# Expert rows of U and V gathered by separate 4 KB transfers into rings of five and seven buffers, instead of one 8 KB transfer into a ring of six

**Profile.** How to read it: one execution, slowest core, us unless ns; L and a number is a source line. 1 busy time by engine, 2 the same in 40 slices (tenths; PEclk the granted TensorE clock), 3 DMA queues, 4 the chain that set the end, 5 groups by cost and what they waited for, 6 DMA issues and landing times.

```text
span 700.4 us, 7079 instructions; the slowest of 8 cores (684.5 to 700.4 us)
## 1 busy us (share of the span) xinstructions
PE 541.4 (77%) x2420; PEld 356.7 (51%) x2420; DVE 411.3 (59%) x872; ACT 295.7 (42%) x633; POOL 247.2 (35%) x176
## 2 busy tenths in 40 slices
PE   3898989999999856776775875975866857867565
PEld 3897889988889743332331432422422422422145
DVE  3957468543533466755746747647638647653357
ACT  5730645243225443344353533534434443543343
POOL 2997032032005823423333333432533335334211
PEclk9999999699999985899999998998999989989988
DMA  8842253141069876999999999999999999999980
GB/s 226 292 129 59 73 163 98 61 121 61 1 205 321 271 234 224 322 327 345 333 337 337 324 344 342 333 334 318 341 335 332 342 326 330 331 346 327 342 286 30
DMA packets 33206, 178.62 MB, mean 255 GB/s; under 512 B 3713, under 2 KB 10258, under 8 KB 13074
## 3 DMA queue, kind: packets, MB, share of 16 engines
q0 software_dynamic: 18432, 134.23, 57.0%
q1 hardware_dynamic: 14738, 43.94, 20.2%
HBM read 177.24 MB, written 0.52 MB: 254 GB/s over the span
## 4 chain that ended last, share of the span: by engine, by line
PE 39%; DMA 36%; DVE 14%; ACT 6%; issue 3%; POOL 0%; SPq 0%; DVEq 0%; ACTq 0%
DMA x_rows<-in_experts,x_expert 32%; PE ps L1593 10%; PE ps L916 8%; DVE x_rows L1488 4%; PE ps L925 4%; PE ps L1110 2%; PE ps L1643 2%; DMA big_raw<-in_xT 2%; PE ps L1098 2%; PE ps L1206 1%; DMA m_late_raw<-in_w_chunks 1%; PE ps L1064 1%; PE ps L1076 1%; ACT x_diag L1359 1%; DVE big L191 1%
## 5 line engine op out<-in xcount | busy, mean ns | idle before, releaser
L1593 PE MATMUL ps<-x_rows,x_diag 128*128 128x512 f32 x508 | 267.2, 655 | 109.8 <-ACT x_diag L1359 109.4
L1488 DVE CUSTOM_DVE_ANT_0 x_rows<-x_rows,xg 128x1024 f32<-128x1024 f32 x128 | 156.1, 1225 | 147.1 <-DMA x_rows<-in_experts,x_expert 146.5
L1317 POOL DMA_INDIRECT x_rows<-in_experts,x_expert x128 | 143.6, 1122 | 255.0 <-PE ps L1593 245.3
L1593 PEld LDWEIGHTS ps<-x_rows,x_diag 128*128 128x128 f32 x508 | 94.7, 205 | 237.3 <-ACT x_diag L1359 162.1
L1350 ACT ACTIVATE x_acts<-x_dots,s_norm 128x1 f32<-128x1 f32 x128 | 37.6, 294 | 221.7 <-DVE x_dots L1488 220.8
L916 PE MATMUL ps<-w_H,big 128*128 128x256 f32 x320 | 65.6, 300 | 0.0
L1565 PE MATMUL ps<-big,hT 128*128 128x256 f32 x168 | 55.1, 430 | 7.2 <-POOL big L191 7.0
L916 PEld LDWEIGHTS ps<-w_H,big 128*128 128x128 f32 x320 | 54.7, 206 | 0.7 <-issue 0.6
L1359 ACT ACTIVATE x_diag<-s_ident,x_weight 128x128 f32<-128x128 f32 x127 | 51.0, 401 | 4.2
L916 PE MATMUL ps<-w_L,big 128*128 128x256 f32 x160 | 47.4, 296 | 0.0
L1565 PEld LDWEIGHTS ps<-big,hT 128*128 128x128 f32 x168 | 30.5, 218 | 26.8 <-issue 19.7
(11 more groups left out here) (291 smaller groups left out, 845.1 us busy)
## 6 DMA issues: line engine op xcount, KB each, us to landing
w_L_raw<-in_w_chunks SPq DMA_DIRECT2D x13, 1024.0 KB, 7.7
big_raw<-in_w_chunks SPq DMA_DIRECT2D x8, 1024.0 KB, 10.8
big_raw<-in_xT SPq DMA_DIRECT2D x8, 512.0 KB, 12.5
big_raw<-in_x_before SPq DMA_DIRECT2D x6, 512.0 KB, 4.2
w_H_raw<-in_w_chunks SPq DMA_DIRECT2D x3, 1024.0 KB, 9.4
m_late_raw<-in_w_chunks SPq DMA_DIRECT2D x2, 1024.0 KB, 10.1
x_rows<-in_experts,x_expert POOLq DMA_INDIRECT x128, 13.6
m_k_raw<-in_w_chunks SPq DMA_DIRECT2D x1, 1024.0 KB, 10.5
```

Of the source, the lines that this page charges most:

```text
L1317: nc.gpsimd.indirect_dma_start(rows[i % RING][:], None, a["experts"], bass.IndirectOffsetOnAxis(ap=expert[:, i:i + 1], axis=0))\
L1488: V.tensor_tensor_reduce(out=u, in0=u, in1=xg[:], scale=1.0, scalar=0.0, op0=ALU.mult, op1=ALU.add, accum_out=dots[:, i:i + 1]).then_inc(m ...
L1593: last = mm(ps[:, 4 + half, :], diag[i % DIAG][:], rows[i % RING][:, D + half * BANK:D + (half + 1) * BANK], start=(i == 0), stop=(i == LA ...
```

**Timings so far.**

| what | value |
|---|---|
| time, median of 3 runs | 698.81 us (697.92 to 699.62) |
| span of the profiled execution, slowest core | 700.4 us |
| spans of the 8 cores | 684.5 to 700.4 us |
| gathers on GpSimd (L1317), 128 | 143.6 us busy, 1122 ns of one; 245.3 us idle on TensorE's L1593 |
| gather, from issue to landing, median | 13.6 us |
| dot products on VectorE (L1488), 128 | 156.1 us busy; 146.5 us idle on the gather |
| products with V on TensorE (L1593), 508 | 267.2 us busy |
| software queue (the gathers) | 18432 packets, 134.23 MB, 57.0% of 16 engines' span |
| chain that ended last | 32% of the span in the gathers, the largest entry |

**Task.**

```python
    def block(args):
        xb, ib, gb = args
        ub = jnp.take(u_table, ib, axis=0)
        a = jnp.einsum('td,thkd->thk', xb, ub).astype(jnp.float32)
        act = (jax.nn.gelu(a, approximate=False) * gb).astype(xb.dtype)
        vb = jnp.take(v_table, ib, axis=0)
        return jnp.einsum('thk,thkd->td', act, vb)
```

**Patch.** The host passes U and V as two tables. Each slot has two indirect transfers of 128 x 4 KB, issued one behind the other by GpSimd from the same indices: U into one of five buffers of 4 KB a partition, freed by the dot product (`dots_done`), V into one of seven, freed by TensorE (`rows_used`). The twelve small buffers take the room of the six large ones. The dot product waits for U alone, TensorE's product for V. The three scratch tiles of the end now lie in U buffers; the last loads on SyncE wait for both transfers of the last slot. To have enough semaphores, several that counted one event each are merged into others (left out below, with the lines that only rename them).

```diff
@@ -78,7 +78,7 @@
 W_RING = 3
 
 ROOT_BITS, ROOT_STEPS = float(0x5F3759DF), 3
-RING = 6
+U_RING, V_RING = 5, 7
 
 SUF_PP, SUF_PO, SUF_OP, SUF_HALF, SUF_ROW, SUF_ALL = range(6)
 
...
@@ -786,7 +788,7 @@
                 TT(kend_lo[t], k_s[:, t, 0:GK], kend_hi[t].bitcast(F32), ALU.subtract).then_inc(m["kend_lo"], 1)
 
             dve.wait_ge(m["intra_done"], GH)
-            dve.wait_ge(m["attn_zero"], 1)
+            dve.wait_ge(m["far_ready"], ATTN_ZERO)
             dve.wait_ge(m["const_in"], CONSTS)
             scores = ps[:, 4:6, :].rearrange("p b (i t q) -> p b i t q", i=GP, t=2)
             for n in range(NCHUNK):
...
@@ -1240,7 +1241,8 @@
         def sb(name, shape, dt=F32):
             return sc.enter_context(nc.sbuf_tensor(name, shape, dt))
 
-        rows = [sb(f"x_rows{i}", [P, 2 * D]) for i in range(RING)]
+        u_rows = [sb(f"x_u_rows{i}", [P, D]) for i in range(U_RING)]
+        v_rows = [sb(f"x_v_rows{i}", [P, D]) for i in range(V_RING)]
         g_ple, g_final = sb("x_g_ple", [P, D]), sb("x_g_final", [P, D])
 
         q_nat, qr = sb("x_q_nat", [P, 2 * P]), sb("x_qr", [P, 2, P])
...
@@ -1264,7 +1266,7 @@
         p_part = [t[:, 0:KP, :] for t in hT]
 
         LAST = SLOTS - 1
-        squares, opened, out = (rows[(LAST - 3 + i) % RING][:, 0:D] for i in range(3))
+        squares, opened, out = (u_rows[(LAST - 3 + i) % U_RING] for i in range(3))
         NC_ = D // CW
         GATE_BANKS = (2, 3, 6, 7)
 
...
@@ -1288,12 +1291,14 @@
                 sp.wait_ge(*done)
             sp.dma_start(embed[:, 0:KP * P], a["pT"]).then_inc(m["g_in"], 16)
 
-            sp.wait_ge(row_in[(LAST - 1) % RING], 16 * ((LAST - 1) // RING + 1))
+            sp.wait_ge(u_in[(LAST - 1) % U_RING], 16 * ((LAST - 1) // U_RING + 1))
             sp.dma_start(g_ple[:], a["g_ple"].partition_broadcast(P)).then_inc(m["g_in"], 16)
-            sp.wait_ge(row_in[LAST % RING], 16 * (LAST // RING + 1))
+            sp.wait_ge(u_in[LAST % U_RING], 16 * (LAST // U_RING + 1))
+            sp.wait_ge(v_in[LAST % V_RING], 16 * (LAST // V_RING + 1))
             for n in range(C_GATE + 2, C_END):
                 W.load(sp, n)
-            sp.dma_start(g_final[:], a["g_final"].partition_broadcast(P)).then_inc(m["final_in"], 16)
+            sp.wait_ge(m["g_in"], 32)
+            sp.dma_start(g_final[:], a["g_final"].partition_broadcast(P)).then_inc(m["g_in"], 16)
             for half in range(2):
                 cols = slice(half * BANK, (half + 1) * BANK)
                 sp.wait_ge(m["out_ready"], half + 1)
...
@@ -1311,12 +1316,15 @@
             for i in range(SLOTS):
                 if i % HALF == 0:
                     pool.wait_ge(m["expert_ready"], i // HALF + 1)
-                if i >= RING:
-
-                    pool.wait_ge(m["rows_used"], i - RING + 1)
-                nc.gpsimd.indirect_dma_start(rows[i % RING][:], None, a["experts"],
-                                             bass.IndirectOffsetOnAxis(ap=expert[:, i:i + 1], axis=0))\
-                    .then_inc(row_in[i % RING], 16)
+                at = bass.IndirectOffsetOnAxis(ap=expert[:, i:i + 1], axis=0)
+                if i >= U_RING:
+
+                    pool.wait_ge(m["dots_done"], i - U_RING + 1)
+                nc.gpsimd.indirect_dma_start(u_rows[i % U_RING][:], None, a["peer_u"], at).then_inc(u_in[i % U_RING], 16)
+                if i >= V_RING:
+
+                    pool.wait_ge(m["rows_used"], i - V_RING + 1)
+                nc.gpsimd.indirect_dma_start(v_rows[i % V_RING][:], None, a["peer_v"], at).then_inc(v_in[i % V_RING], 16)
             W.lo(pool, C_GATE + 2)
 
         def scalar(act):
...
@@ -1413,7 +1421,7 @@
         def vector(dve):
             V = nc.vector
             TT, TS = V.tensor_tensor, V.tensor_scalar
-            steps = Steps(dve, m["dve"])
+            steps = s["dve_steps"]
 
             def inverse_rms(i, parts):
 
...
@@ -1483,8 +1491,8 @@
 
             def dot(i):
 
-                dve.wait_ge(row_in[i % RING], 16 * (i // RING + 1))
-                u = rows[i % RING][:, 0:D]
+                dve.wait_ge(u_in[i % U_RING], 16 * (i // U_RING + 1))
+                u = u_rows[i % U_RING][:]
                 V.tensor_tensor_reduce(out=u, in0=u, in1=xg[:], scale=1.0, scalar=0.0, op0=ALU.mult, op1=ALU.add,
                                        accum_out=dots[:, i:i + 1]).then_inc(m["dots_done"], 1)
 
...
@@ -1518,7 +1526,8 @@
 
             for half in range(2):
                 cols = slice(half * BANK, (half + 1) * BANK)
-                v = rows[LAST % RING][:, D + half * BANK:D + (half + 1) * BANK]
+                v = v_rows[LAST % V_RING][:, cols]
+                dve.wait_ge(v_in[LAST % V_RING], 16 * (LAST // V_RING + 1))
                 dve.wait_ge(m["rows_used"] if half else m["half_used"], LAST if half else 1)
                 steps(TT(x1[:, cols], x1[:, cols], ps[:, 4 + half, :], ALU.add))
                 dve.wait_ge(m["weighed"], SLOTS)
...
@@ -1589,8 +1598,9 @@
             def add_v(i):
 
                 pe.wait_ge(m["diag_ready"], i + 1)
+                pe.wait_ge(v_in[i % V_RING], 16 * (i // V_RING + 1))
                 for half in range(2):
-                    last = mm(ps[:, 4 + half, :], diag[i % DIAG][:], rows[i % RING][:, D + half * BANK:D + (half + 1) * BANK],
+                    last = mm(ps[:, 4 + half, :], diag[i % DIAG][:], v_rows[i % V_RING][:, half * BANK:(half + 1) * BANK],
                               start=(i == 0), stop=(i == LAST - 1), skip_group_check=True)
                     if i == LAST - 1 and half == 0:
                         last.then_inc(m["half_used"], 1)
...
@@ -1790,7 +1800,8 @@
         "g_gla": a["g_gla_out"][0].reshape(GW),
         "g_peer": a["g_peer"][0], "g_ple": a["g_ple"][0], "g_final": a["g_final"],
         "keysT": np.ascontiguousarray(a["peer_sub_keys"][0].reshape(2 * PH, KEYS, P).transpose(2, 0, 1)),
-        "experts": np.concatenate([a["peer_u"][0], a["peer_v"][0]], axis=1),
+        "peer_u": a["peer_u"][0],
+        "peer_v": a["peer_v"][0],
     }
 
 
```

**Predicted.** The prediction took the DMA engines as the bound while gathers run, about 400 us for 128 slots. From 698.8 us it added 5 for smaller packets and took off 1.5 at the last slot: 702.3 us, range 692 to 715 us.

**After the run.** The kernel now needs 2.8% more time.

The changed kernel takes 719.48 us (719.05 to 720.25) against 699.21 us for the kernel before, run beside it on the same chip: a ratio of 1.0281, 95% interval 1.0261 to 1.0301, slower by 20.3 us. The forecast was 702.3 us in a range of 692 to 715 us. The side was right and the size was not.

A forecast was written before the change was run, and what follows sets the result against it.

The forecast's parts named there:

- The side: Whole kernel: slower by over 0.2% with chance 0.53, within 0.2% with 0.17, faster by over 0.2% with 0.3.
- The DMA engines bound the stage, and freeing U buffers earlier gains next to nothing: Gather stage: DMA engines busy 0.99, 128 slots about 400 us; earlier U buffers only keep a full queue full.
- The way to a faster kernel: Gather stage: free packets, seven V buffers lifting DMA share to 1.00 or above, about 693.5 us; faster given 0.3.
- The small packets cost 0 to 4% of 400 us, taken as 1.3%, 5 us: Gathers: packets halved to 4 KB and doubled in number slow the DMA engines, plus 5 us.
- GpSimd's second issue fits into its idle time: GpSimd, each slot: the second gather's issue, about 1.1 us, adds no time to the kernel.
- The last slot gives 1.5 us back: End of gathers: U lands about 1.5 us ahead of V, so the last dot product overlaps V's transfer, minus 1.5 us.

**Why the prediction had the side right and the size wrong.**

**The main cause.** Fetching U and V as two 4 KB rows makes the DMA engines, which bound the expert stage, take longer for the same bytes. The gathers' time on the 16 engines rose from 399.2 us (57.0% of 700.4) to 411.0 us (57.2% of 718.5), 11.8 of the 20.3 us. Nearly all of that is a price for each packet: at the median two packets of 4 KB took 2 x 159 = 318 ns where one of 8 KB took 309 ns, and a packet that only counts a transfer as done took 9 ns. Each engine has 1024 such pairs and 128 more counts, 9.2 + 1.2 = 10.4 us. The rest of the loss comes from U and V lying in two tables. On one chip the kernel took 722.35 us with two tables, and 713.53 us with U and V of an expert side by side in one, with all else of the change kept: 8.8 us. With two tables the engines run apart, so that some are idle while the gathers wait for the last of them.

The table adds up the packets' times between the first and the last packet of rows, divided by the 16 engines (us, mean of the 8 cores). The second and the last row are each from a chip of their own, the third and the fifth from one chip:

| kernel | gather stage | engines busy | idle |
|---|---|---|---|
| before: one 8 KB row, ring of six | 401.9 | 398.1 | 3.8 |
| two 4 KB rows, one table, ring of six | 416.4 | 411.8 | 4.6 |
| two 4 KB rows, one table, rings of five and seven | 414.7 | 411.1 | 3.6 |
| changed kernel, beside the kernel before | 420.3 | 410.5 | 9.8 |
| changed kernel, beside the one with one table | 423.4 | 413.5 | 9.8 |
| two 4 KB rows, two tables, ring of six | 426.4 | 409.6 | 16.8 |

So the change costs 12.4 us of busy time and 6.0 us of idle time, and the part behind the stage is 1.3 us shorter. Two tables instead of one cost 2.4 us busy and 6.2 us idle on the same chip. How far the engines run apart shows in the 16 counts of a gather, on the cores where all were recorded: from the first to the last count it took 1.4 to 1.8 us in the kernel before (median of a core's gathers), 3.6 to 4.4 us with one table and the new rings, and 5.3 to 7.1 us in the changed kernel.

**"The DMA engines bound the stage, and freeing U buffers earlier gains next to nothing": right for the bound, and right for the rings as long as the engines keep together.** VectorE's own busy time was unchanged (156.1 and 156.3 us), and its wait for gathers grew by 18.3 us. With one table the two ring schemes took 1.0174 (one ring of six) and 1.0179 (five and seven) times the kernel before. With two tables they took 1.0395 and 1.0281, and the engines' idle time was 16.8 and 9.8 us: there the new rings seem to take up some of it, but these two ran on different chips. Six and six buffers instead of five and seven gave 1.0299, no gain. The way to a faster kernel, a higher DMA share by more in flight, didn't come: the share of the stage fell from 0.99 to 0.97.

**"The small packets cost 0 to 4% of 400 us, taken as 1.3%, 5 us": the mis-sized term.** It measured 11.8 us, 3.0% of 399.2, within its bounds but more than twice the pick. The error lies in the loads from which it was read, two windows of the kernel before said to be mostly in 4 KB rows. The DMA view of these windows, 12 to 16 us and 20 to 24 us:

```profile
DMA packets 348, 1.30 MB, mean 326 GB/s; under 512 B 35, under 2 KB 35, under 8 KB 348
...
DMA packets 394, 1.35 MB, mean 338 GB/s; under 512 B 43, under 2 KB 171, under 8 KB 302
```

In the second, 92 of 394 packets were of 8 KB, 0.75 of the 1.35 MB, and just this window gave the bound of 331 GB/s of a full share, that is of no cost. The first has no packet of 8 KB: 326 GB/s at a share of 1.01, 323 GB/s of a full share, against 331 to 337 for the 8 KB rows, is 2.5 to 4.3%, 10 to 17 us, and the measured 11.8 us lies in that. The whole gather stage showed 325 GB/s at a share of 0.99 with one table.

The Trainium skill, page "DMA: Bandwidth & Descriptors", section "Why small descriptors are slow (HBM only)", gives a fixed 3 cycles of the internal bus for each packet beside one cycle for 32 bytes. An estimate from it is 2 x (128 + 3) = 262 against 256 + 3 = 259 cycles for 8 KB, 1.2%. The trace agrees with the direction and measures more, 3.0%; the measurement decides.

**"GpSimd's second issue fits into its idle time": right.** With two issues a slot and one table, the DMA engines were idle for 3.6 us of the stage (mean of the cores), no more than the 3.8 us of the kernel before. A memset of 1074 ns behind each gather left the kernel before at a ratio of 0.9993. And with V fetched by SyncE, so that GpSimd had one issue a slot and 265.7 us of waiting, 4 KB rows still held the engines for 411.4 us and the kernel took 1.0125, with 10.5 us of V's transfers done ahead of the stage. In the changed kernel 12% of the chain that ended last was GpSimd's own work, but before its last U gather, as the share began to fall, it waited 2.4 us for a dot product to free a buffer, so it wasn't what the engines lacked.

**"The last slot gives 1.5 us back": right.** V landed at 691.24 us and the final sum started 0.75 us later, against 2.01 us before: 1.3 us. It was far too small to matter beside the rest.

**The missing step.** The sum took 16 engines as one pipe with a mean rate, and put nothing for engines that run apart. A gather lands when the last engine has done its part, and a ring lets the others go ahead only as far as it has buffers. On the slowest core the engines' idle time in the stage rose from 4.1 to 10.8 us, 6.7 us, of which 5.0 us lay in the last 15 us of the stage; before, the last 15 us had none. On one chip this, with a little more busy time, made the difference between a loss of 1.8% and one of 2.8%.

**What stays open.** Why two tables make engines run apart wasn't settled: no run varied the distance between U and V, and the traces don't say which engine did a packet. The Trainium skill, "DMA: Bandwidth & Descriptors", section "Latency and other measured facts", says that engines 7 and 15 are usually slower than the others in traces, with contention at the rings of descriptors that GpSimd writes as its best guess for the reason. That the 15th and the 16th count of the last gathers came late would fit; no run here shows which engines they were. The one run of two tables with a single ring ran on another chip than the changed kernel, so how much the new rings save there is open too.

**What to carry to other kernels.**

Where the DMA engines are the bound, keep in one transfer and one row what the same index fetches: two 4 KB rows in place of one of 8 KB cost 1.8% of this kernel even when they lay side by side, and 2.8% from two tables. When the same bytes are to come in smaller packets, take the rate for them from a stretch of the same trace, and look up the packet sizes in that stretch before you use it. Don't take a small transfer for a small packet either: eight rows of 64 B went in one packet of 512 B. And look at the last microseconds of a gather stage: a DMA share that falls in steps while consumers still wait says that a few engines lag, which a mean rate doesn't tell.

**What the runs showed of the hardware.**

- A packet cost about 9 ns beside its bytes: at the median 309 ns for 8 KB, 159 ns for 4 KB and 9 ns for one that only counts a transfer as done.
- The place of rows in memory matters to random 4 KB gathers of the same size and number: 722.35 us from two tables, 713.53 us from one. The engines were busy 413.5 and 411.1 us and idle 9.8 and 3.6 us in the stage (mean of the cores).
- A lagging engine sets an even pace: at the end of the changed kernel dot products started 2.55 us apart, while the DMA share was down to a tenth. An engine's share of a slot is 16 x 159 + 2 x 9 ns = 2.56 us.
- GpSimd could be held 1074 ns longer in every slot of about 3.1 us at no cost (0.9993).
- A second gather of 128 x 64 B a slot cost 1.37%, 10.2 us for 128 of them, with hardly any bytes; on the slowest core its packets of 512 B and its counts took 9.3 us of each engine.
